# The decays of a gated recurrence written to PSUM instead of SBUF, in a decoder layer on eight cores

## The edit

The decays of blocks 0 to 5 are written to PSUM banks 6 and 7 in turn, and the scans of these blocks read them there. Blocks 6 and 7 keep their slots in SBUF. GpSimd keeps its scratch in the SBUF ring. As there are two banks, ScalarE waits before it writes the decays of block b (2 to 5) until the scan of block b-2 is complete.

```diff
         tbank = bank[6:8]
+        a_bank = [t[:, :].rearrange("p (c t) -> p c t", c=2) for t in tbank]
...
+        def decay_of(b):
+
+            return a_bank[b % len(a_bank)] if b < LAST_SCANS[0] else a_ring[b % RGS]
+
...
             def decays_of(b):
                 act.wait_ge(rg_log, 2 * b + 2)
-                act.activation(a_ring[b % RGS], ra_t, ACT.Exp).then_inc(rg_act, 1)
+                if len(a_bank) <= b < LAST_SCANS[0]:
+                    act.wait_ge(rg_scanned, 3 * (b - len(a_bank) + 1))
+                act.activation(decay_of(b), ra_t, ACT.Exp).then_inc(rg_act, 1)
...
             def scan(b):
 
-                a, h = a_ring[b % RGS], b_ring[b % RGS]
+                a, h = decay_of(b), b_ring[b % RGS]
```

## What the kernel has to compute

```python
def rglru_mixer(xr, gate, conv_w, conv_b, wa, ba, wx, bx, lam):
    bsz, L, _ = xr.shape                                   # L = 2048, 256 channels
    xpad = jnp.pad(xr, ((0, 0), (RG_CONV - 1, 0), (0, 0)))
    xc = conv_b
    for k in range(RG_CONV):
        xc = xc + conv_w[k] * xpad[:, k:k + L]
    xb = xc.reshape(bsz, L, RG_BLOCKS, RG_BLOCK)
    r = jax.nn.sigmoid(jnp.einsum('blhi,hij->blhj', xb, wa).reshape(bsz, L, D_RG) + ba)
    ig = jax.nn.sigmoid(jnp.einsum('blhi,hij->blhj', xb, wx).reshape(bsz, L, D_RG) + bx)
    log_a = -RG_C * r * jax.nn.softplus(-lam)
    a = jnp.exp(log_a)                                     # the decays
    mult = jnp.sqrt(-jnp.expm1(2.0 * log_a))
    bvals = mult * (ig * xc)
    _, h = lax.associative_scan(_real_linear_combine, (a, bvals), axis=1)   # h[t] = a[t] h[t-1] + bvals[t]
    return h * jax.nn.gelu(gate)
```

## Baseline

| | us |
|---|---|
| median of 3 timed runs | 756.47 |
| lowest and highest of them | 752.71, 781.65 |
| the profiled execution's own time | 751.27 |
| its span on the slowest core | 748.5 |
| spans of the eight cores | 738.9 to 748.5 |
| VectorE busy | 457.3 (61%) |
| TensorE busy | 668.8 (89%) |
| 280 to 320 us: VectorE, ScalarE, GpSimd busy | 38.85, 35.33, 32.66 of 40 |
| 320 to 360 us: VectorE, ScalarE, GpSimd busy | 38.95, 26.20, 33.49 of 40 |

### Profiler output for the unedited kernel

The page is one execution under the profiler, slowest core; times in us unless marked ns, Lnnn a source line. Parts: engine busy times, 40 slices in busy tenths (PEclk is TensorE's granted clock), DMA queues, the critical chain, the costliest instruction groups (busy, mean ns, idle before and its releaser), DMA issues.

```text
span 748.5 us, 9168 instructions; the slowest of 8 cores (738.9 to 748.5 us)
## 1 busy us (share of the span) xinstructions
PE 668.8 (89%) x3236; PEld 532.5 (71%) x3236; DVE 457.3 (61%) x832; ACT 392.3 (52%) x680; POOL 362.7 (48%) x353
## 2 busy tenths in 40 slices
PE   3978999989989989997387898899999999999995
PEld 2736767657868878876265676688778888888884
DVE  5877667797999779999979777444421111111114
ACT  3126355416766998886363345734643344443442
POOL 3111121100015688888714333344377688888873
PEclk9999887887879999999579899999999999999998
DMA  8944654253001111111202000058655456556511
GB/s 252 336 124 113 186 151 113 97 149 92 0 1 57 57 56 57 63 51 43 70 0 85 1 1 1 15 178 262 235 167 170 145 194 186 180 195 189 188 46 56
DMA packets 22780, 85.44 MB, mean 114 GB/s; under 512 B 2640, under 2 KB 5072, under 8 KB 20048
## 3 DMA queue, kind: packets, MB, share of 16 engines
q1 hardware_dynamic: 22736, 84.88, 36.1%
HBM read 73.33 MB, written 9.44 MB: 111 GB/s over the span
## 4 chain that ended last, share of the span: by engine, by line
PE 51%; DVE 31%; ACT 9%; POOL 4%; issue 4%; DMA 1%; DVEq 0%; POOLq 0%; ACTq 0%
PE bank L1662 13%; PE bank L1653 10%; PE bank L1655 10%; PE bank L1654 10%; DVE hits_long L1319 5%; PE bank L1753 4%; PE bank L1625 3%; DVE stats L1055 2%; PE bank L1806 2%; DVE area_d L1363 2%; DVE scores L1117 2%; ACT hits_short L830 2%; POOL rstd L519 1%; DVE cand_i L1336 1%; ACT area_b L943 1%
## 5 line engine op out<-in xcount | busy, mean ns | idle before, releaser
L1662 PE MATMUL bank<-area_a,area_b 128*128 128x256 f32 x512 | 115.3, 386 | 0.0
L1662 PEld LDWEIGHTS bank<-area_a,area_b 128*128 128x128 f32 x512 | 99.2, 194 | 13.8
L686 POOL TENSOR_TENSOR area_l_parts<-area_b,area_l_parts 128x1024 fp32r<-128x1024 f32 x36 | 85.6, 2397 | 20.5 <-ACT area_l_parts L934 20.5
L686 POOL TENSOR_TENSOR area_l_parts<-area_c,area_l_parts 128x1024 fp32r<-128x1024 f32 x34 | 80.8, 2399 | 26.7 <-ACT area_l_parts L934 26.7
L1662 PE MATMUL bank<-area_d,area_a 128*128 128x320 f32 x256 | 85.7, 497 | 0.0
L1653 PE MATMUL bank<-area_l_parts,keys_parts 128*128 128x512 f32 x208 | 82.0, 394 | 0.0
L1655 PE MATMUL bank<-area_l_parts,keys_parts 128*128 128x512 f32 x208 | 81.1, 390 | 0.0
L1654 PE MATMUL bank<-area_l_parts,keys_parts 128*128 128x512 f32 x208 | 81.0, 389 | 0.0
L1319 DVE TENSOR_SCALAR_CACHE_REDUCE hits_long<-scores,cand_i 128x2048 f16<-128x2048 f32 x31 | 72.7, 2346 | 1.0
L1662 PEld LDWEIGHTS bank<-area_d,area_a 128*128 128x128 f32 x256 | 55.0, 221 | 23.2 <-issue 0.6
L1564 DVE SCALAR_TENSOR_TENSOR area_d<-area_d,bank 128x256 f32<-128x256 f32 x22 | 9.3, 422 | 99.5 <-ACT area_d L1029 99.5
(11 more groups left out here) (307 smaller groups left out, 1456.7 us busy)
## 6 DMA issues: line engine op xcount, KB each, us to landing
area_b<-in_ffn_w_up SPq DMA_DIRECT2D x22, 512.0 KB, 3.6
area_c<-in_ffn_w_up SPq DMA_DIRECT2D x22, 512.0 KB, 3.9
area_b<-in_x_seq SPq DMA_DIRECT2D x16, 512.0 KB, 8.5
h_spill<-area_a SPq DMA_DIRECT2D x8, 1024.0 KB, 6.2
area_a<-h_spill SPq DMA_DIRECT2D x8, 1024.0 KB, 6.0
area_b<-in_ffn_w_down SPq DMA_DIRECT2D x12, 512.0 KB, 3.3
area_c<-in_ffn_w_down SPq DMA_DIRECT2D x10, 512.0 KB, 3.3
ring<-in_w_out SPq DMA_DIRECT2D x8, 512.0 KB, 3.9
```

The costliest lines, as they stand in the source:

```text
L686: pool.tensor_tensor(low, ring_of(m)[0], high.bitcast(f32), ALU.subtract).then_inc(split_low, 1)
L1662: return pe.matmul(dst, left, right, start=start, stop=stop)
```

## Forecast, written ahead of the run

The prediction took VectorE's counting passes and scans to bound the stretch; 3 of 4.3 us saved left 753.5 us from 756.47, put at 752.5 because the profiled execution and one timed run lay below that median; range 747.5 to 758 us.

## Timing with the edit

Run time went down by 1.2%.

| | before | after |
|---|---|---|
| executions | 14 | 14 |
| median of all, us | 756.48 | 754.82 |
| lowest, us | 749.05 | 742.65 |
| ratio of the executions that are compared | 1 | 0.9881 (0.9844 to 0.9918) |
| the profiled execution: its own time, its longest span, us | 751.27, 748.5 | 742.65, 740.9 |

By the ratio the kernel became 1.2% faster, or 9 us; 0.9881 of 756.48 us is 747.5 us. By the medians of all executions it gained 1.7 us. Which of the two is the worth of the change is the question of this document.

The account below looks back on a forecast made before the run.

Parts of the forecast that it names:

- VectorE's own durations set the time where the change acts, and their saving comes off the median: From 271 to 366 us the chain of waits runs on VectorE while TensorE waits; 3 us come off the 756.47 us median.
- Each scan pair falls to about 1.45 us: Four scan pairs on VectorE's chain, slowed by contention needing two SBUF operands, fall from 1.78 to 3.37 us to about 1.45.
- 4.3 us come off VectorE: The four scan pairs on the chain took 10.11 us together; less 4 x 1.45 us, that saves VectorE 4.3 us.
- The added wait does not bind: Block 5's decays began at 331.29 us; the block 3 scan they need began at 317.17 and took 1.78 us.
- Of 4.3 us about 3 reach the end, as the branch of GpSimd and ScalarE takes its part: Block 7's gates on ScalarE ended at 368.7 us, so that branch must shorten too; 3 us of gain expected.
- A slower read from PSUM as the way to lose: Scans reading PSUM run at half rate: five pairs each cost 1.4 us more, giving 759 to 760 us.

## Looking back

### Why the prediction was wrong

The forecast was a gain of about 3 us through VectorE's scans, and a time of 752.5 us (747.5 to 758), against a measured ratio of 0.9881, which is a gain of 9 us and 747.5 us. On the cores of TensorE's higher clock its mechanism was right and its size near; what failed is the step from there to the time of the kernel, which is set on cores of a lower clock and on another path.

**The main cause of the measured outcome.** The time of this kernel is that of its slowest core, and that core is chosen by TensorE's clock more than by the change. When both kernels ran again on one chip, cores with a granted clock of 0.92 to 0.93 over the execution needed 742.0 us of span before the change (146 spans) and 740.1 after it (42 spans), and cores with 0.89 to 0.905 needed 753.5 us in both. In the first comparison the ratio counts six of the 14 executions of the changed kernel. These are the ones that had no core at the lower clock; they took 742.65 to 749.26 us, and the other eight had a median of 756.2 us. Their mean of 745.8 us and the ratio of 0.9881 put the kernel before at about 755 us, which is the time of executions with cores at the lower clock: 11 of its 14 executions took 755.6 us or more and only one took less than 752 us. When both ran again, none of the 10 executions of the changed kernel was free of such a core, 35 of 36 of the kernel before had one, and the ratio was 0.9992 (0.9981 to 1.0003). So the change is worth about 1.9 of the 9 us at the higher clock and nothing at the lower, and most of the rest is how often the lower clock came in the executions that were compared.

Two things stay open. The clocks of the 14 executions of the kernel before were not recorded; whether the change itself makes the lower clock rarer is not shown, and that it came in all 10 later executions speaks against a large effect. And the two executions of the kernel before that are known to have had no core at the lower clock took 745.45 us and, beside the first comparison, 751.27 us, with three cores of the latter at 744.9 to 748.5 us; on that chip a part of the difference at the higher clock may be more than 1.9 us.

**VectorE's own durations set the time where the change acts, and their saving comes off the median.** This is the step that failed. The first half is right only for the cores of the higher clock. On a core of the changed kernel where TensorE's clock was 0.83 and then 0.81 between 212 and 335 us, TensorE was busy without a gap. The chain that ended last lay on its matmuls from 226.2 to 335.5 us and then on GpSimd's work on the last two blocks; VectorE stood idle for 3.69 and 6.21 us, and the first exponential started at 377.6 us, where it started at 367.5 us on a core of the higher clock in the same execution. With an eighth of the feature matmuls left out of the kernel before, cores ended at 745.1 instead of 754.0 us although the clock in this stretch was still 0.82 on the core that was read, and the chain there lay on VectorE's search. That shows that TensorE is what a core of the lower clock waits for. The prediction read one execution in which no core was at the lower clock, took a gain of 3 us from it, and subtracted that from a median of 756.47 us, which belongs to cores where the gain was nothing (753.5 us before and after). That its 752.5 us still lies near the measured times is no support for the step.

The Trainium skill, "TensorE: Matmul & The Clock Gate", section "Seeing it yourself", tells of a limiter that takes the clock of a whole die to 13/16 of full, 81.2%, when several of its cores run dense matmuls at once. The measured 0.81 agrees with that figure. That it takes the die as a whole does not agree: between 265 and 335 us of one execution of the changed kernel cores 4 and 5 were at 0.81, while cores 6 and 7 of the same die were at 0.98 and 1.00, and the measurement decides.

**Each scan pair falls to about 1.45 us.** Right: 1.38 or 1.39 us on every core, where the same pairs had taken 1.39 to 3.37. With the decays in a separate part of SBUF, two slots and all waits as in the change, the pairs took 1.39 to 3.37 us again. So the scan waits for GpSimd because both of its long operands are in SBUF, and not because they lie near GpSimd's scratch. The Trainium skill, "SBUF — State Buffer", section "SBUF: two separate sides", says that VectorE and GpSimd share one pair of SBUF ports as an exclusive lock, held for a whole instruction, and that a VectorE operation with two SBUF inputs needs it against a GpSimd instruction that reads SBUF; the trace agrees, as 1.38 and 3.37 us for equal work show.

**4.3 us come off VectorE.** Mis-sized by what it left out. In VectorE's stretch of the counting passes and scans of blocks 1 to 4 on core 0, the scans gave 4.03 us and the carry copies, which the prediction left as they were, 1.38 us; but 3.63 us came back on the step that forms the next threshold. It works on one element per partition and had two tensors in SBUF; its 15 executions rose from 7.19 to 10.82 us. The stretch shrank by 2.15 us, from 70.10 to 67.95, and on core 5, which the prediction had read, by 3.60 us, from 71.54 to 67.94. When the step was given one tensor operand and a per-partition scalar, each took 0.21 us and the stretch 61.78 us, so it was the second tensor operand in SBUF that had made it wait.

**The added wait does not bind.** Right. ScalarE had no idle time before the decays of blocks 0 to 5 on any of the eight cores.

**Of 4.3 us about 3 reach the end, as the branch of GpSimd and ScalarE takes its part.** Near at the higher clock: the first exponential came 2.3 us earlier on core 0 and 4.3 us on core 5, counted from the start of VectorE's stretch, and the median span fell by 1.9 us. The branch does limit the gain: with another 6.2 us taken off that stretch, by the threshold step with one tensor operand, the spans at the higher clock fell by only 1.1 us, to 739.0, and VectorE stood idle for 3.25 us before the gates of block 7. The change itself had used up nearly all that VectorE could give before that branch sets the first exponential.

**A slower read from PSUM as the way to lose.** It did not happen: on core 5 of the changed kernel one scan took 718 to 744 ns with its decays in PSUM, and 724 to 752 ns in blocks 6 and 7, where both operands came from SBUF.

### What to carry to other kernels

Before a saving is taken off a median, find out which cores and which clock that median belongs to; a stage that waits for VectorE at TensorE's full clock can wait for TensorE at 0.81 of it. Compare cores of like clock: a ratio of execution times can set the best executions of one kernel against the usual ones of the other. A VectorE instruction that reads two tensors in SBUF can wait for GpSimd's instruction however short it is (0.16 to 1.53 us for one element per partition), so put one of them in PSUM or make it a scalar. And when one such wait is removed, add up all instructions that have the same need before counting the gain: the wait may only move to the next of them.

### What the runs showed of the hardware that was not expected

- The granted clock differs by pairs of cores in one execution: 0.896 to 0.901 on cores 0 to 5, 0.924 and 0.930 on cores 6 and 7. Between 265 and 335 us this was 0.81 on cores 0 to 5 against 0.98 and 1.00 on cores 6 and 7. In the 53 us before, TensorE was busy for 53.00 us on core 0 and 52.97 us on core 7, at 0.83 and 0.94.
- With less TensorE work, the mean clock of the cores did not rise but fell: no core of the two kernels with an eighth of the features left out was above 0.90, though more than half of the spans of the kernel before had been at 0.92 to 0.93 on the other chip. Which of the two, the chip or the work, did this was not separated: beside them, 10 of the 56 spans of the full kernel were at 0.92 to 0.93.
- A copy of 128x2 took 1.05 us beside GpSimd and 0.17 us without that wait; the threshold step of 128x1 took from 0.16 to 1.53 us. For such instructions the wait is several times the work. The copy reads only one tensor from SBUF and writes one, so two inputs in SBUF are not the only case that waits.
- After the search, TensorE comes back from two pauses (10.0 us without a matmul, then 6.5 us before the change and 5.0 us after it) at a granted clock of 0.50, which is 1.2 GHz. On core 0 four transposes took 0.66 us at 369.93 us before the change; after it the like group at 369.62 us still took 1.12 us. The granted clock from 364 to 375 us was 0.80 before and 0.59 after, and from the start of the first to that of the last exponential 108.1 us passed instead of 106.8. A part of what the earlier stage gains is lost there on this core:

```profile
369.93 0.66 PE L1625 MATMUL bank<-ident,area_b 128*128 128x128 f32 x4 [1.35 <-ACT area_b L943]
```

```profile
369.62 1.12 PE L1632 MATMUL bank<-ident,area_b 128*128 128x128 f32 x4 [1.30 <-ACT area_b L950]
```
